# ScalarE's copies of the gate tiles: last or first in each round of the branches

## The chip, the cores and the metric

The kernel runs on one core of one Trainium2 chip. The metric is the device time of one launch in microseconds (us), the median over runs. TensorE (PE) does the matrix products and transposes, VectorE (DVE) and ScalarE (ACT) the element-wise work, GpSimd (POOL) a few products and small transfers, and SyncE (SP) issues nearly all transfers of weights. Each engine works off its own instructions in the order in which the program lists them; between engines there are semaphores only. All arithmetic is in 32-bit floats.

## The reference, cut to what matters

The model has two transformer layers with a mixture of experts and then a second block. What matters here is the mixer of the first two layers. It has three branches, and a gate for each:

```
proj = h @ w_in                                  # qa ka va | ub | qc kc vc | gates
y_a = diff_attention(qa, ka, va) @ w_proj_a      # 4 heads, two softmax maps each, 256 tokens
y_b = conformer_conv(ub) @ w_proj_b + b_proj_b   # 31 taps, layer norm, silu
y_c = stick_breaking(qc, kc, vc) @ w_proj_c      # 8 heads, log space
g   = sigmoid(gates)                             # 3 gates x 1024 columns
merged = g[0] * y_a + g[1] * y_b + g[2] * y_c
return merged @ w_out
```

After it come the router, which chooses 8 of 64 experts for each token, and the experts.

## The kernel before

**Stages.** Each layer runs projections, branches, merge, the start of the experts (norm, router, ranking), and the experts. Each engine has a generator for each stage (`pe_branches`, `act_branches`, `dve_branches`, ...), which issues that engine's instructions in program order. The kernel's author writes this order by hand.

**The order in the branches.** `side_by_side` (L1448) interleaves five streams on an engine. Each stream is a generator cut by PAUSE into segments. After a preamble (three segments of `first`, one of `stick`) it goes in rounds: in each round it takes one segment of every stream, in the order first, second, stick, conv, later. `first` works on heads 0 and 2 of the differential attention, `second` on heads 1 and 3, `stick` on the four pairs of stick-breaking heads, `conv` on the end of the convolution (mean, squares, norm), and `later` on gates 0 and 1: 16 tiles of 128 columns by 256 tokens. In round r (from 0) `first` is at its segment r+3, `second` at r, `stick` at r+1, `conv` and `later` at r. PE, ACT and DVE go by the same rounds, so that what one does in a round is ready for the next in a later one.

**The gate tiles.** On PE (`pe_beside`, L1477) tile k is a product of 8 matmuls at the end of round 2k (they show as 16 records on L270, `ps<-hT,ring`). All 16 tiles use PSUM bank 5, and each waits until ACT has copied the tile before it out. On ACT (`act_beside`, L1493) the copy of tile k (L1501) is in round 2k+1:

```
yield PAUSE
for br, kept in enumerate((K.gate_a, K.gate_b)):
    for k in range(8):
        K.ac.wait_ge(*(yield ("gate_kept_ps", l, br, k)))
        K.ac.activation(kept[:, k, :], K.ps["gate_kept_ps", l, br, k][:, 0:256], ACT.Copy)
        yield from pause(2)
```

The two sums of the convolution on PE (rounds 9 and 13) use bank 5 too, and so do their readers on ACT (L1421 in round 10, L1427 in round 14).

**What else ACT does in the odd rounds:**

| round | ACT, ahead of the copy | who needs it next |
|---|---|---|
| 1, 9, 17, 25 | stick: abs, exp, ln (L1367, L1370, L1373) | DVE L1396 in the round after, then PE L1343 two rounds after |
| 5, 21 | first: exp (L1270, two maps); second: copy of the turned map (L1274); stick: exp (L1377) | PE in round 6, 22: second's products L1237 (a bank that L1274 empties), stick's products with v (need L1377) |
| 7, 23 | stick: copy out (L1380) | eight rounds later |
| 11, 27 | second: copy of the turned map (L1274) | PE's product with v in the round after |
| 13, 29 | second: square (L1279); stick: exp (L1377) | PE in the round after: L1257, and stick's products with v |
| 15 | first: exp (L1270); second: ln and exp of the norm (L1284, L1287); stick: L1380 | DVE L1311 to L1318 and L1323 in round 16, and then PE's first product of the next head of `second` (L1237), whose bank is held until L1323 has read it |
| 31 | second: ln and exp of the norm (L1284, L1287); stick: L1380 | DVE L1323, and then the first product of the merge |
| 3, 19 | nothing | |

**The merge** (`pe_merge`, `act_merge`, `dve_merge`) begins on PE with the products of `oa` with w_proj_a. They wait for L1323 of heads 2 and 3.

**Loads.** SP issues the weights in one order through a ring of 11 units; a load waits until PE has done with the tiles that it overwrites. The loads of all but the first 6 experts wait for the ranking.

Of the kernel before, what the change touches and what calls it, by code (L numbers as in the profile page):

```python
# [239 lines left out]
def step(stream):  # L240

    got = None
    while True:
        try:
            key = stream.send(got)
        except StopIteration:
            return False
        if key == PAUSE:
            return True
        got = yield key  # L250


def pause(n):
    for _ in range(n):
        yield PAUSE
# [87 lines left out]
def C(K, name):  # L343
    o, n = CONST_COLS[name]
    return K.cst[:, o:o + n]
# [915 lines left out]
def act_diff(K, l, heads):  # L1261
    ac, M = K.ac, K.diff[heads[0]]
    s, st, at = M["s"], M["st"], M["at"]
    for hd in heads:
        for i in range(2):
            w = (i + 1) * P
            yield from pause(2)
            ac.wait_ge(*(yield ("d_neg", l, hd, i)))
            for mp in range(2):
                ac.activation(s[:, mp, 0:w], s[:, mp, 0:w], ACT.Exp, bias=st[:, 2 + mp:3 + mp],  # L1270
                              accum_out=st[:, 4 + mp:5 + mp]).then_inc(*K.act("d_exp", l, hd, i, mp))
            yield from pause(3)
            ac.wait_ge(*(yield ("d_turned", l, hd, i)))
            ac.activation(at[:, i:2 * i + 1, :], K.ps["d_turned", l, hd, i][:, 0:w].rearrange("p (k t) -> p k t", k=i + 1),  # L1274
                          ACT.Copy).then_inc(*K.act("d_at", l, hd, i))
            yield PAUSE
        yield PAUSE
        ac.wait_ge(*(yield ("d_pv", l, hd)))
        ac.activation(M["o"], K.ps["d_pv", l, hd][:, 0:256], ACT.Square).then_inc(*K.act("d_sq", l, hd))  # L1279
        yield from pause(2)  # L1280
        ac.wait_ge(*(yield ("d_ss", l, hd)))
        if hd != heads[0]:
            ac.wait_ge(*(yield ("d_oa", l, heads[0])))
        ac.activation(M["a"], K.ps["d_ss", l, hd][:, 0:256], ACT.Ln, bias=C(K, "eps"),  # L1284
                      scale=1.0 / P).then_inc(*K.act())
        ac.wait_ge(*K.act.all())
        ac.activation(M["a"], M["a"], ACT.Exp, scale=-0.5).then_inc(*K.act("d_rstd", l, hd))  # L1287
        yield PAUSE
# [70 lines left out]
def act_stick(K, l):  # L1359
    ac, z, e = K.ac, K.stick_z, K.stick_e  # L1360
    for c in range(4):
        yield from pause(2)
        for u in range(2):
            ac.wait_ge(*(yield ("s_z", l, c, u)))
            if c > 0:
                ac.wait_ge(*(yield ("s_pv", l, c - 1, u)))
            ac.activation(e[u], z[u], ACT.Abs).then_inc(*K.act("s_abs", l, c, u))  # L1367
        for u in range(2):
            ac.wait_ge(*K.ev["s_abs", l, c, u])
            ac.activation(e[u], e[u], ACT.Exp, scale=-1.0).then_inc(*K.act("s_exp", l, c, u))  # L1370
        for u in range(2):
            ac.wait_ge(*K.ev["s_exp", l, c, u])
            ac.activation(e[u], e[u], ACT.Ln, bias=K.ones[:, 0:1]).then_inc(*K.act("s_ln", l, c, u))  # L1373
        yield from pause(4)
        for u in range(2):
            ac.wait_ge(*(yield ("s_log", l, c, u)))
            ac.activation(e[u], z[u], ACT.Exp).then_inc(*K.act("s_a", l, c, u))  # L1377
        yield from pause(2)
        ac.wait_ge(*(yield ("s_pv", l, c, 1)))
        ac.activation(K.oc[:, c, :], K.ps["s_pv", l, c, 1][:, 0:256], ACT.Copy).then_inc(*K.act("s_oc", l, c))  # L1380
# [36 lines left out]
def act_conv(K, l):  # L1417
    ac = K.ac
    yield from pause(10)
    ac.wait_ge(*(yield ("c_sum", l)))  # L1420
    ac.activation(K.lnm, K.ps["c_sum", l][:, 0:256], ACT.Copy, scale=1.0 / 512).then_inc(*K.act("c_mean", l))  # L1421
    yield from pause(2)
    ac.wait_ge(*(yield ("c_centred", l)))
    ac.activation(K.ob, K.acc, ACT.Square).then_inc(*K.act("c_sq", l))
    yield from pause(2)
    ac.wait_ge(*(yield ("c_ss", l)))
    ac.activation(K.lnr, K.ps["c_ss", l][:, 0:256], ACT.Ln, bias=C(K, "eps"), scale=1.0 / 512).then_inc(*K.act())  # L1427
    ac.wait_ge(*K.act.all())
    ac.activation(K.lnr, K.lnr, ACT.Exp, scale=-0.5).then_inc(*K.act("c_rstd", l))
# [15 lines left out]
    yield PAUSE  # L1445


def side_by_side(first, second, stick, conv, later):  # L1448

    for f in (first, first, first, stick):  # L1450
        yield from step(f)
    streams = [first, second, stick, conv, later]
    while streams:
        for f in list(streams):
            if not (yield from step(f)):
                streams.remove(f)


def pe_branches(K, l):
    K.te.wait_ge(*(yield ("rope", l, 3)))  # L1460
    later = pe_beside(K, l)
    yield from side_by_side(pe_diff(K, l, (0, 2), (0, 1)), pe_diff(K, l, (1, 3), (2, 3)), pe_stick(K, l, 4, (6, 7)),
                            pe_conv(K, l, 5), later)


def act_branches(K, l):
    K.ac.wait_ge(*(yield ("rope", l, 3)))
    K.ac.preload_act_table_set(LN_EXP)
    later = act_beside(K, l)
    yield from side_by_side(act_diff(K, l, (0, 2)), act_diff(K, l, (1, 3)), act_stick(K, l), act_conv(K, l), later)  # L1470


def dve_branches(K, l):
    yield from side_by_side(dve_diff(K, l, (0, 2)), dve_diff(K, l, (1, 3)), dve_stick(K, l), dve_conv_end(K, l), pause(1))
# [18 lines left out]
def act_beside(K, l):  # L1493
    yield PAUSE
    for br, kept in enumerate((K.gate_a, K.gate_b)):
        if br == 1:
            for key in early_parts(l)[-2:]:
                K.ac.wait_ge(*(yield ("mod_kept", *key)))
        for k in range(8):
            K.ac.wait_ge(*(yield ("gate_kept_ps", l, br, k)))  # L1500
            K.ac.activation(kept[:, k, :], K.ps["gate_kept_ps", l, br, k][:, 0:256],  # L1501
                            ACT.Copy).then_inc(*K.act("gate_kept", l, br, k))
            yield from pause(2)
# [2064 lines left out]
def act_layer(K, l):  # L3568
    yield from act_projections(K, l)
    yield from act_branches(K, l)  # L3570
    yield from act_merge(K, l)
    yield from act_moe_start(K, l)
    yield from act_experts(K, l)
    yield from meet(K, K.ac, K.act, ("experts", l))
# [94 lines left out]
```

## Time and profile before

| | us |
|---|---|
| median of 3 runs | 2543.87 (2540.30 to 2548.76) |
| the profiled execution, own time | 2548.82 |
| its span | 2547.1 |
| PE busy | 2461.0 (97%) |
| DVE busy | 732.0 (29%) |
| ACT busy | 516.4 (20%) |
| DMA, mean of the span | 249 GB/s |

The profiled execution took 1.7 us more than its span, and 5 us (0.2%) more than the median. The branches of layer 0 lie at 172 to 263 us of the span, those of layer 1 at 1042 to 1133. In a row of the timeline the first number is the start, the second the duration, and the bracket at its end tells how long the engine had been idle and what ended that. A row of PE can begin up to 0.16 us ahead of the end of the row before it, as matmuls overlap; the starts of rows are compared with starts.

### The profile page before, as it was taken

The numbers are of one execution on the slowest core, as the hardware profiler recorded it, in microseconds if no ns is written. First come the engines' busy times: TensorE is split into PE (matmuls) and PEld (weight loads), VectorE is DVE, ScalarE is ACT, GpSimd is POOL, SyncE is SP. The second block draws the span as 40 slices with busy tenths as digits, with TensorE's granted clock in tenths as the row PEclk, the third lists the DMA queues.
The fourth block names the chain that finished last, engine by engine and source line by source line (L and its number), as shares of the span: only waits on it lengthen the run. The fifth ranks groups of instructions, "written<-read, shape, count | busy, mean of one in ns | idle before, by whom it ended". The sixth has DMA issues, their size and how long they took to land.

```text
span 2547.1 us, 30663 instructions
## 1 busy us (share of the span) xinstructions
PE 2461.0 (97%) x12219; PEld 1506.7 (59%) x12219; DVE 732.0 (29%) x2000; ACT 516.4 (20%) x1114; POOL 107.6 (4%) x150
## 2 busy tenths in 40 slices
PE   7999999999999899999999999999999999999998
PEld 4768785444444367687844544445546677664664
DVE  0484123121111116731321221111232322321154
ACT  2224211000000121351110000012222121211164
POOL 4010000000000001000000000000000000001110
PEclk9999999999999999999999999999999999999999
DMA  9862746999999998528489999998206211210310
GB/s 346 295 232 100 268 200 251 420 410 416 421 421 397 398 332 302 190 100 305 198 343 420 407 419 422 420 417 328 64 0 215 66 34 66 83 58 1 116 67 17
DMA packets 177177, 634.54 MB, mean 249 GB/s; under 512 B 13072, under 2 KB 47160, under 8 KB 127360
## 3 DMA queue, kind: packets, MB, share of 16 engines
q1 hardware_dynamic: 171296, 621.74, 62.7%
q0 software_dynamic: 5296, 10.71, 1.2%
q8 instruction: 101, 1.65, 0.3%
q14 instruction: 52, 0.43, 0.0%
q10 hardware_dynamic: 432, 0.01, 0.0%
HBM read 630.28 MB, written 3.52 MB: 249 GB/s over the span
## 4 chain that ended last, share of the span: by engine, by line
PE 89%; DMA 7%; ACT 1%; SPq 1%; DVE 1%; issue 1%; POOL 0%; ACTq 0%; DVEq 0%
PE ps L270 44%; PE ps L1933 12%; PE ps L1965 6%; PE ps L1978 6%; PE ps L1907 5%; DMA ar<-in_w 4%; PE ps L1544 2%; PE ps L634 2%; PE ps L2623 2%; PE ps L1022 1%; PE ps L3213 1%; DMA ring<-in_w_mod 1%; DMA ring<-in_w 1%; PE ps L1949 1%; SPq L526 1%; DMA cst<-in_w 1%
## 5 line engine op out<-in xcount | busy, mean ns | idle before, releaser
L270 PE MATMUL ps<-hT,ring 128*128 128x256 f32 (+2 forms) x2480 | 643.8, 416 | 5.1 <-ACT xT L1501 3.7
L270 PEld LDWEIGHTS ps<-hT,ring 128*128 128x128 f32 (+1 forms) x2480 | 463.1, 189 | 177.2 <-issue 118.1
L1933 PE MATMUL ps<-ring,ar 128*32 128x512 f32 (+2 forms) x1328 | 342.3, 605 | 23.7 <-DMA ar<-in_w 23.7
L1933 PE MATMUL ps<-ar 128*64 128x512 f32 (+2 forms) x720 | 286.1, 614 | 3.7 <-DMA ring<-in_w 3.7
L1933 PEld LDWEIGHTS ps<-ring,ar 128*32 128x32 f32 (+2 forms) x1328 | 103.2, 126 | 223.1 <-issue 220.8
L1978 PE MATMUL ps<-ar 128*128 128x512 f32 x400 | 184.8, 604 | 0.0
L1907 PEld LDWEIGHTS ps<-ar,hT 128*128 128x128 f32 x1344 | 154.8, 192 | 12.0 <-issue 11.7
L1907 PE MATMUL ps<-ar,hT 128*128 128x128 f32 x1344 | 161.2, 276 | 0.0
L270 PE MATMUL ps<-ring,hT 128*128 128x256 f32 (+1 forms) x640 | 156.5, 402 | 0.0
L270 PEld LDWEIGHTS ps<-ring,hT 128*128 128x128 f32 x640 | 120.9, 190 | 40.1 <-issue 25.9
L2249 DVE TENSOR_TENSOR ar<-ar,ps 128x256 f32<-128x256 f32 x50 | 21.1, 422 | 429.2 <-ACT ar L2098 417.5
L270 PE MATMUL ps<-ring,ar 128*128 128x512 f32 x320 | 139.8, 593 | 0.9 <-DVE ar L3442 0.9
L1978 PEld LDWEIGHTS ps<-ar 128*128 128x128 f32 x400 | 71.8, 189 | 111.9 <-issue 110.9
L1965 PE MATMUL ps<-ar 128*64 128x512 f32 (+1 forms) x272 | 126.6, 608 | 0.0
L2098 ACT ACTIVATE ar<-ps 128x256 f32<-128x256 f32 x50 | 19.2, 384 | 500.4 <-PE ps L1933 500.4
L1933 PEld LDWEIGHTS ps<-ar 128*64 128x64 f32 (+2 forms) x720 | 78.8, 128 | 44.5 <-issue 44.4
L270 PEld LDWEIGHTS ps<-ring,ar 128*128 128x128 f32 x320 | 60.3, 190 | 72.8 <-issue 70.7
L270 PE MATMUL ps<-ar,ring 128*128 128x256 f32 (+1 forms) x416 | 100.8, 400 | 1.9 <-DMA ring<-in_w_proj_b 1.9
L1159 DVE SCALAR_TENSOR_TENSOR ar<-ar,wdw 128x256 f32<-128x256 f32 x240 | 98.0, 483 | 0.0
L1965 PE MATMUL ps<-ring,ar 128*32 128x512 f32 (+2 forms) x256 | 93.6, 608 | 2.3 <-DMA cst<-in_w 2.3
L270 PEld LDWEIGHTS ps<-ar,ring 128*128 128x128 f32 x416 | 79.9, 192 | 20.9 <-issue 7.5
L1965 PE MATMUL ps<-xT,ar 128*64 128x512 f32 (+1 forms) x184 | 86.5, 614 | 0.0
(442 smaller groups left out, 2552.2 us busy)
## 6 DMA issues: line engine op xcount, KB each, us to landing
ring<-in_w SPq DMA_DIRECT2D x198, 1024.0 KB, 19.5
ar<-in_w SPq DMA_DIRECT2D x124, 1024.0 KB, 14.2
ring<-in_w_mod SPq DMA_DIRECT2D x36, 2048.0 KB, 10.8
ring<-in_w_in SPq DMA_DIRECT2D x28, 2048.0 KB, 14.8
ring<-in_ab_w_in SPq DMA_DIRECT2D x28, 1024.0 KB, 11.9
xT<-in_w SPq DMA_DIRECT2D x23, 1024.0 KB, 15.3
cst<-in_w SPq DMA_DIRECT2D x21, 1024.0 KB, 17.7
hT<-in_w SPq DMA_DIRECT2D x18, 1024.0 KB, 21.5
```

The lines of the kernel that those rows point to most:

```text
L270: ins = te.matmul(o, l, r, start=(first and i == 0), stop=(last and i == len(pairs) - 1), skip_group_check=lax)
L526: sp.dma_start(dst, src).then_inc(landed[k], 16)
L634: ins = te.matmul(b[32 * t:32 * t + 32, :], col(2 * t + s), w[:, 2 * t + s, :], start=(s == 0), stop=(s == 1))
L1022: ins = te.matmul(b[:, :], h[:, kk, i * P:(i + 1) * P], w[0][:, kk, :], start=(kk == 0), stop=(kk == 7))
L1159: ins = ve.scalar_tensor_tensor(K.acc[:, c, :], K.hpad[:, c, k:k + 256], tap, K.acc[:, c, :], ALU.mult, ALU.add)
L1544: ins = te.matmul(b[:, 0:256], w[kk // 4][:, kk % 4, k::8], K.merged[:, kk, :], start=(kk == 0), stop=(kk == 7))
L1907: ins = te.matmul(b[:, (k % 4) * P:(k % 4 + 1) * P], K.hx[:, i, k * P:(k + 1) * P], K.f_s[p % 2][:, i, :], start=(i == 0), stop=(i == 1))
L1933: ins = te.matmul(b[cols, :], K.x_b[:, kk, cols], weights_up(K, l, r)[:, :, kk, :], start=(kk == 0), stop=(kk == 7))
L1949: ins = te.transpose(b[:, j * P:(j + 1) * P], K.g_b[:, j::2], K.ident)
L1965: ins = te.matmul(b[cols, :], K.t_b[:, j * P + cols.start:j * P + cols.stop], weights_down(K, l, r, j, q), start=(j == 0), stop=(j == 1))
L1978: ins = te.matmul(K.banks[2 * i + q][:, :], K.wT[p % 2][:, i * P:(i + 1) * P], K.o_b[:, q * 512:(q + 1) * 512], start=False, stop=False, s ...
L2623: ins = te.matmul(b[:, cols], w[:, kk, c * P:(c + 1) * P], h[:, kk, cols], start=(kk == 0), stop=(kk == 7))
```

## The change

`side_by_side` gets a parameter that puts `later` at the head of the list of streams. Only ACT's call sets it; PE's and DVE's orders stay. The preamble stays as well. So in ACT's rounds 1, 3, ..., 31 the wait for gate tile k and its copy stand ahead of the work of `first`, `second`, `stick` and `conv`; in its even rounds `later` issues nothing, and the order is as it was. No instruction is added or removed.

```diff
-def side_by_side(first, second, stick, conv, later):
+def side_by_side(first, second, stick, conv, later, later_first=False):
 
     for f in (first, first, first, stick):
         yield from step(f)
-    streams = [first, second, stick, conv, later]
+    streams = [first, second, stick, conv]
+    streams.insert(0 if later_first else 4, later)
     while streams:
@@
-    yield from side_by_side(act_diff(K, l, (0, 2)), act_diff(K, l, (1, 3)), act_stick(K, l), act_conv(K, l), later)
+    yield from side_by_side(act_diff(K, l, (0, 2)), act_diff(K, l, (1, 3)), act_stick(K, l), act_conv(K, l), later, True)
```

## Rows read from the trace of the kernel before

**Rows 1.** Page, part 4: the chain that ended last, by engine.
```profile
PE 89%; DMA 7%; ACT 1%; SPq 1%; DVE 1%; issue 1%; POOL 0%; ACTq 0%; DVEq 0%
```

**Rows 2.** Windows: stretch and its length; busy by engine; PEclk, DMA share, GB/s.
```profile
172.00:263.00 91.00, 86.86 (x497) 72.95 (x494) 46.94 (x126) 39.70 (x110) 1.39 (x2) 1.00 0.37 133
396.00:895.00 499.00, 475.35 (x2816) 226.10 (x2814) 96.81 (x332) 44.90 (x86) 4.84 (x5) 0.98 0.99 403
```

**Rows 3.** Timeline of PE in the branches: gate products that waited for a copy.
```profile
179.51 3.72 PE L270 MATMUL ps<-hT,ring 128*128 128x256 f32 x16 [1.86 <-ACT xT L1501]
...
227.13 3.72 PE L270 MATMUL ps<-hT,ring 128*128 128x256 f32 x16 [0.45 <-ACT ar L1501]
...
1049.87 3.72 PE L270 MATMUL ps<-hT,ring 128*128 128x256 f32 x16 [1.84 <-ACT xT L1501]
```

**Rows 4.** Timeline of ACT, round 1: stick's six instructions, then the copy.
```profile
176.36 0.99 ACT L1367 ACTIVATE ar<-ar 128x384 f32<-128x384 f32 x2 [1.48 <-DVE ar L1391]
...
179.09 0.36 ACT L1501 ACTIVATE xT<-ps 128x256 f32<-128x256 f32 x1
```

**Rows 5.** Timeline of all engines, rounds 3 to 6.
```profile
184.23 0.35 DVE L1318 SCALAR_TENSOR_TENSOR ar<-ar 128x128 f32<-128x128 f32 x1
...
187.99 0.51 ACT L1270 ACTIVATE ar<-ar 128x256 f32<-128x256 f32 x1 [4.34 <-DVE ar L1308]
...
189.15 0.92 ACT L1377 ACTIVATE ar<-ar 128x384 f32<-128x384 f32 x2
...
189.97 1.14 PE L270 MATMUL ps<-ar 128*64 128x128 f32 x12
...
191.05 1.13 PE L270 MATMUL ps<-hT,ring 128*128 128x256 f32 x4
```

**Rows 6.** Timeline of all engines, rounds 8 to 10 (the last row is cut at 205).
```profile
195.78 3.72 PE L270 MATMUL ps<-hT,ring 128*128 128x256 f32 x16
...
201.69 1.99 PE L270 MATMUL ps<-ar,cst 128*128 128x256 f32 x8 [1.52 <-ACT xT L1501]
...
204.16 1.13 PE L270 MATMUL ps<-hT,ring 128*128 128x256 f32 x4 [0.26 <-ACT ar L1421]
```

**Rows 7.** Timeline of all engines, rounds 15 and 16.
```profile
217.55 0.38 ACT L1270 ACTIVATE ar<-ar 128x128 f32<-128x128 f32 x1
...
218.81 0.42 ACT L1287 ACTIVATE ar<-ar 128x256 f32<-128x256 f32 x1
...
219.67 0.48 DVE L1323 SCALAR_TENSOR_TENSOR ar<-ps,par,ar 128x256 f32<-128x256 f32 x1
...
221.88 0.38 ACT L1501 ACTIVATE xT<-ps 128x256 f32<-128x256 f32 x1 [2.38 <-PE ps L270]
...
222.86 1.35 PE L270 MATMUL ps<-hT,ring 128*128 128x256 f32 x5
```

**Rows 8.** Timeline of all engines, rounds 21 to 24.
```profile
237.07 0.38 ACT L1501 ACTIVATE ar<-ps 128x256 f32<-128x256 f32 x1 [1.76 <-PE ps L270]
...
238.67 3.72 PE L270 MATMUL ps<-hT,ring 128*128 128x256 f32 x16
...
239.21 0.17 DVE L1308 TENSOR_SCALAR ar<-ar 128x2 f32<-128x2 f32 x1
...
242.43 0.38 ACT L1501 ACTIVATE ar<-ps 128x256 f32<-128x256 f32 x1 [3.27 <-PE ps L270]
...
242.97 0.51 ACT L1270 ACTIVATE ar<-ar 128x256 f32<-128x256 f32 x1
```

**Rows 9.** Timeline of all engines, rounds 29 to 31 and the merge's first product.
```profile
257.84 0.38 ACT L1501 ACTIVATE ar<-ps 128x256 f32<-128x256 f32 x1 [2.25 <-PE ps L270]
...
258.27 0.47 ACT L1284 ACTIVATE ar<-ps,cst 128x256 f32<-128x256 f32 x1
...
259.24 3.72 PE L270 MATMUL ps<-hT,ring 128*128 128x256 f32 x16
...
262.80 1.46 PE L270 MATMUL ps<-ar,ring 128*128 128x256 f32 x6
```

## Prediction

> **What bounds the kernel now.** I read the page's chain first: PE carries 89% of it [rows 1]. Whatever delays PE's list of instructions, or closes a hole in it, moves the end, provided that nothing later gives the time back. Next the windows: in the branches PE is busy 86.9 of 91 us at a granted clock of 1.00, that is at 2.4 GHz, and DMA is at 0.37 of its time [rows 2]. So there are about 4.1 us of holes to gain in each layer, and no transfer bounds this stage. Then PE's own timeline, for the holes. Four in layer 0 end with a reader of bank 5: 1.86 us at 179.51 and 0.45 at 227.13 [rows 3], 1.52 at 201.69 and 0.26 at 204.16 [rows 6]. Layer 1 repeats the first to 0.02 us [rows 3], so I work out one layer and double it.
>
> Two of the holes are due to the order on ACT. In round 1 the copy of tile 0 stands behind stick's six instructions, 2.73 us from 176.36 to 179.09 [rows 4], while the tile was done at 177.5 (1.86 ahead of 179.51, less a short transpose). The same holds in round 9. The 0.45 is the bare turn of one bank: tile done, copy, next product; it stays.
>
> **What the move adds: a wait at the head of the round.** The copy of tile k waits for a product that PE begins at the end of round 2k and that takes 3.72 us. Behind it, on ACT's list, now stand all the head and stick instructions of round 2k+1. That ACT doesn't pass a waiting instruction can be seen in rounds 23 and 24: the inputs of the exp at 242.97 were ready at 239.38 (DVE's row at 239.21 plus 0.17), but the copy of tile 11 waited until 242.43, and the exp came 0.54 us after that [rows 8]. In rounds 5, 15, 21, 29 and 31 the order before has ACT do such work during the gate product. So I walk through the odd rounds, with T the start of a copy (0.02 to 0.04 us after its tile is done). The instruction behind a copy starts at T+0.28 (two copies take 0.54, from 242.43 to 242.97) [rows 8]; a product that waits for a copy begins 0.42 after the copy's start (179.09 to 179.51) [rows 3, 4].
>
> - Round 1: T = 177.66, so tile 1 begins at 178.08 and not at 179.51: a gain of 1.43. In round 4 PE's transpose needs DVE's L1318, which ends at 184.58 [rows 5]. DVE is full there with taps and doesn't move; PE arrives about 0.3 us early and waits. Gain so far 1.1.
> - Round 5: the exp of `first` began at 187.99 and stick's exps at 189.15, 1.16 later, for 0.92 [rows 5]; both were over before PE asked. Now: exp at T+0.28, stick's exps from T+1.44 to T+2.36. PE needs them for stick's products with v, 0.55 for each half (189.97 to 191.05) [rows 5], so tile 3 begins at T+3.0. Before it was at T+1.6, by round 21, where T can be read (237.07 to 238.67) [rows 8]. That is 1.4 lost against 1.1 gained: **+0.3** for rounds 1 to 6.
> - Round 9: here the copy goes ahead of stick's 2.73 us; PE's sum starts with no hole, but its reader L1421 comes behind stick and L1279 on ACT, at T+0.28+2.73+0.27, and tile 5 begins 0.44 later, at T+3.72. Before, T would have been 199.52 (195.78 plus 3.72) and tile 5 began at 204.16, T+4.64 [rows 6]: **-0.9** (not the 1.52 of the hole).
> - Rounds 3, 7, 11, 13, 17, 19, 23, 25, 27: what stands behind the copy is needed only after at least 2 us of other work on PE (in 13 the convolution's second sum of 1.99 us, the length of the first [rows 6]; in 17 and 25 a whole gate product). **0**. Without that cover round 13 would cost as round 29.
> - Round 15: from the first exp to the end of L1287 it is 1.68 us (217.55 to 219.23); DVE's L1323 takes 0.48 [rows 7]. Before it was over at 220.15, ahead of T = 221.88. Now L1323 ends at T+0.28+1.68+0.03+0.48 = T+2.47, about T+2.5. Only then has PE a bank for the next head of `second`, and tile 8 follows two small products later, 0.3 as an estimate from what lies between T and tile 8 now: T+2.8 against T+0.98 before (222.86) [rows 7]: **+1.8**.
> - Round 21: as round 5, with nothing gained ahead of it. Tile 11 at T+3.0 against T+1.6 [rows 8]: **+1.4**.
> - Round 29: the square is at T+0.28 for 0.38, as a copy, and stick's exps from T+0.56 to T+1.5. Tile 15 began at T+1.4 (257.84 to 259.24) [rows 9]; less two halves of 0.55 that leaves 0.3 for PE's L1257. Now L1257 can start at T+0.7, the halves follow at about T+1.1, when the first of stick's exps is done: tile 15 at T+2.2: **+0.8**.
> - Round 31: before, L1284 began at 258.27, while tile 15 was still to come; tile 15 ended at 262.96 and the merge went straight on [rows 9]. Now ln and exp follow its copy: T+0.28, 0.93 for both (0.47 [rows 9] and 0.42 [rows 7], with 0.04 between them), 0.48 for L1323: PE's first product of the merge at T+1.76. **+1.8**.
>
> Sum of a layer: 0.3 - 0.9 + 1.8 + 1.4 + 0.8 + 1.8 = **5.2 us slower**, both layers 10.4. The longest new hole, 1.8 us, is no longer than the one of 1.86 us that is there now, beside which the clock stayed at 1.00 [rows 2, 3], so I put the clock at nothing.
>
> **What gives it back.** Little that I see. SP's loads in the branches and the merge wait for PE to be done with the tiles that they overwrite, so they come later with PE. The experts' stage has DMA at 0.99, 403 GB/s [rows 2], so it is bound by its loads; but the stream of chosen experts starts with the ranking, which lies behind the merge and moves with it. Against its own time the profiled execution goes from 2548.8 to 2559.2; against the median, 2543.9 + 10.4 = **2554.3**.
>
> **Bounds of the sum.** The round-29 and round-31 terms can be 0.3 less each if ACT and PE overlap more than the rows show; rounds 15 and 21 0.2 either way; round 9 between -1.5 (the whole hole) and -0.5; the first term between 0 and +0.6, depending on how far DVE's taps hold PE. The low ends add up to 0 - 1.5 + 1.6 + 1.2 + 0.5 + 1.5 = 3.3, the high ones to 0.6 - 0.5 + 2.0 + 1.6 + 0.8 + 1.8 = 6.3; with all of them at an end at once unlikely I take 3.8 to 6.2 a layer, 7.6 to 12.4 in all: 2551.5 to 2556.3, and the runs before spread by -3.6 and +4.9 about their median.
>
> **Rivals.**
> - *Faster: the copy is what PE waits for.* The two holes close, nothing new opens: (1.86 - 0.44 + 1.52) x 2 = 5.9, 2538.0. This decides if ACT's work in the odd rounds has its inputs only after the gate product anyway. The Trainium skill, Perfetto Trace Analysis, section Optimization Strategy, says to find the gaps on the bounding engine, see which semaphore they wait for, and make those dependencies start sooner; by that rule the copy is to go first, and this time comes out. The holes at 179.51 and 201.69 agree with its first half. Against it are the rows where ACT's work began 4.3 and 4.7 us ahead of the end of the tile (217.55 against 221.88, 258.27 against 262.96) [rows 7, 9]. Chance 0.06.
> - *No change, by smaller stalls.* PE finds other work first in rounds 16 and 32: if the next head's products and the merge's don't wait for L1323, only 0.3 - 0.9 + 1.4 + 0.8 = 1.6 a layer is left, 3.2 in all: 2547.1. For it: I read these bank waits from the code, and no row of before shows PE waiting there. Chance 0.12.
> - *No change, absorbed later.* If the experts' loads run far enough ahead to be bound by something that the branches don't move, the 10 us vanish in the experts: about 2544 to 2547. For it DMA's 0.99 [rows 2]; against it the order of loads. Chance 0.10.
> - That the change does nothing is excluded: the copies move on ACT's list, and the waits with them.
>
> **How the numbers follow.** My forecast has 0.70, 2551.5 to 2556.3 from its bounds; 0.02 is left for something else. About 0.3% (7.6 us) is what a measurement of this kernel tells from no change; the line is at 2551.5, the low end of the forecast, and with the spread of runs about a tenth of that case counts as no change. Slower 0.62, same 0.32, faster 0.06. The range for 8 in 10 takes the forecast with the spread of runs and most of the two middle rivals: 2545 to 2561.
>
> **What would show it.** In the profile after: the gap before tile 1 down from 1.86 to about 0.45; none before the convolution's sum; new idle time of PE of about 1.5 us before L1237 in round 6 and 22 and in round 16 (releasers ACT L1274 or L1377, and DVE L1323), some 0.5 to 0.7 before L1257 in round 30, and 1.8 before the merge's first product; PE's idle time in the branches up from 4.1 to about 9 us a layer. The start of the experts should be 5 us later in layer 0 and 10 in layer 1. I am wrong if ACT's exps in rounds 5, 15 and 21 still start ahead of their tile's copy, or if the branches lengthen by 5 us and the experts end when they did.

## The result, and the profile after

The changed kernel takes 2563.48 us (median of 6 runs, 2560.53 to 2564.79) against 2544.73 for the kernel before (median of 6). The ratio of the series is 1.0065 (95% interval 1.0051 to 1.0079), a little less than the 1.0074 of the two medians. A second series gave 1.0060 (1.0042 to 1.0077). The forecast was slower, at 2554.3, and its range ended at 2561; the loss is some 15 to 19 us where I had 10.4.

PE is still the chain's main part. Two lines of the page of the kernel after, busy time by engine and the chain by engine:

```profile
PE 2469.2 (96%) x12219; PEld 1511.2 (59%) x12219; DVE 732.6 (29%) x2000; ACT 512.5 (20%) x1114; POOL 106.8 (4%) x150
...
PE 89%; DMA 6%; ACT 1%; DVE 1%; SPq 1%; issue 1%; POOL 0%; ACTq 0%; DVEq 0%
```

PE's busy time went up by 8 us although it has the same 12219 instructions: some matmuls took longer. Of these 8 us, 3.4 lie in two products of the branches, and they are the step that I had missed. I cut both timelines at the same instructions: the first matmul of the branches (171.96 and 171.71), the merge's first product (262.80 and 270.93), the router's first product, the first product of the experts, the norm of the next layer.

| stage | before, us | after, us |
|---|---|---|
| branches, layer 0 | 90.84 | 99.22 |
| merge and norm, layer 0 | 113.02 | 113.24 |
| router and ranking, layer 0 | 25.67 | 27.35 |
| experts, layer 0 | 493.83 | 490.06 |
| projections, layer 1 | 147.01 | 147.01 |
| branches, layer 1 | 90.82 | 99.21 |
| merge and norm, layer 1 | 120.12 | 118.48 |
| router and ranking, layer 1 | 25.66 | 27.25 |
| experts, layer 1 | 486.56 | 488.06 |
| rest, to the end of the span | 781.61 | 781.51 |

The branches alone lengthen by 8.38 + 8.39 = 16.8 us, and the span by 16.0. The router, the merge of layer 1 and the experts move both ways; further down it is seen that they do so from one execution to another, in kernels with the branches unchanged too. The first product of the experts starts 10.0 us later in layer 0 and 14.6 in layer 1, where I had 5 and 10.

PE's timeline of the branches of layer 0 after, the rows that ended a wait of over 0.3 us, two that follow one, and the convolution's sum at 200.49 (the last row is cut at 275). The copy stands on L1502 here, and on L1506 in the kernels of the experiments:

```profile
177.76 3.72 PE L270 MATMUL ps<-hT,ring 128*128 128x256 f32 x16 [0.36 <-ACT xT L1502]
...
184.47 0.30 PE L1244 MATMUL ps<-cst,ar 128*128 128x128 f32 x1 [0.37 <-DVE ar L1318]
...
189.84 0.70 PE L1237 MATMUL ps<-ar 64*128 64x256 f32 x2 [0.99 <-ACT ar L1274]
...
191.54 3.72 PE L270 MATMUL ps<-hT,ring 128*128 128x256 f32 x16
...
200.49 1.96 PE L270 MATMUL ps<-ar,cst 128*128 128x256 f32 x8
...
203.66 3.72 PE L270 MATMUL ps<-hT,ring 128*128 128x256 f32 x16 [0.99 <-ACT ar L1421]
...
223.96 0.49 PE L1237 MATMUL ps<-ar 64*128 64x128 f32 x4 [1.75 <-DVE ar L1323]
224.38 5.41 PE L270 MATMUL ps<-hT,ring 128*128 128x256 f32 x16
...
230.34 3.72 PE L270 MATMUL ps<-hT,ring 128*128 128x256 f32 x16 [0.45 <-ACT ar L1502]
...
241.85 0.70 PE L1237 MATMUL ps<-ar 64*128 64x256 f32 x2 [0.99 <-ACT ar L1274]
...
263.53 0.67 PE L1257 MATMUL ps<-ar,cst 128*128 128x256 f32 x2 [0.84 <-ACT ar L1279]
...
270.93 4.34 PE L270 MATMUL ps<-ar,ring 128*128 128x256 f32 x19 [2.00 <-DVE ar L1323]
```

These answer to [rows 3, 5, 6, 7 and 9]. The two holes of before that ended with a copy are gone (1.86 is now 0.36, and the sum of round 9 has no bracket). The 0.45 stays. Five new waits stand where the prediction named them, each with a releaser that it named: L1274 in rounds 6 and 22 (0.99, where I had about 1.5), L1323 in round 16 (1.75, where I had 1.5), L1279 in round 30 (0.84, where I had 0.5 to 0.7) and L1323 ahead of the merge (2.00, where I had 1.8). The 0.37 before PE's transpose at 184.47 and the 0.99 before tile 5, behind L1421, are in the prediction's working of rounds 1 and 9. And tile 8, at 224.38, takes 5.41 us where every other tile takes 3.62 or 3.72.

ACT in round 15 after (against [rows 7], where the exp ran at 217.55, ahead of its tile's copy at 221.88):

```profile
221.38 0.38 ACT L1502 ACTIVATE xT<-ps 128x256 f32<-128x256 f32 x1 [4.24 <-PE ps L270]
221.66 0.39 ACT L1270 ACTIVATE ar<-ar 128x128 f32<-128x128 f32 x1
...
222.92 0.42 ACT L1287 ACTIVATE ar<-ar 128x256 f32<-128x256 f32 x1
```

ACT sits 4.24 us at the head of the round, and the exp follows at T+0.28, as worked out.

The windows of the kernel after: the whole branches, the stretch of the hole, the stretch of tile 8, and the router's first product:

```profile
171.70:270.90 99.20, 90.44 (x496) 74.40 (x493) 46.92 (x127) 38.36 (x111) 1.38 (x2) 0.98 0.34 123
...
221.40:224.40 3.00, 1.25 (x13) 0.91 (x13) 1.77 (x7) 2.18 (x8) 0.00 (x0) 1.00 0.50 130
224.40:229.80 5.40, 5.40 (x19) 4.25 (x17) 1.50 (x5) 0.00 (x0) 0.00 (x0) 0.68 0.84 316
...
384.17:389.50 5.33, 5.33 (x17) 2.89 (x17) 2.08 (x6) 2.65 (x7) 0.00 (x0) 0.68 0.65 272
```

PE's idle time in the branches is 8.8 us (4.1 before [rows 2]). The granted clock is 1.00 through the hole and 0.68 on average in the 5.4 us of tile 8: PE ran for a part of it at the lower of its two levels, 1.2 GHz, and not at 2.4. Against the 3.72 us of the same product at full clock that costs 1.69 us.

### The profile page after: what moved, and what is told of

Its sections match the earlier page's. It is cut to its first block, busy times and chain, and to the rows that moved or that the text cites. A ratio compares the mean times of both kernels' runs of the same rounds, so it can differ in the third digit from the quotient of the medians.

```text
span 2563.1 us, 30663 instructions
## 1 busy us (share of the span) xinstructions
PE 2469.2 (96%) x12219; PEld 1511.2 (59%) x12219; DVE 732.6 (29%) x2000; ACT 512.5 (20%) x1114; POOL 106.8 (4%) x150
## 4 chain that ended last, share of the span: by engine, by line
PE 89%; DMA 6%; ACT 1%; DVE 1%; SPq 1%; issue 1%; POOL 0%; ACTq 0%; DVEq 0%
PE ps L270 43%; PE ps L1934 13%; PE ps L1966 6%; PE ps L1979 6%; PE ps L1908 5%; DMA ar<-in_w 4%; PE ps L1545 2%; PE ps L634 2%; PE ps L2624 2%; PE ps L1022 1%; PE ps L3214 1%; DMA ring<-in_w_mod 1%; PE ps L1950 1%; DMA ring<-in_w 1%; PE ps L3362 1%; DMA cst<-in_w 1%
```

## The experiments

Theory: the change costs what ACT's waits at the head of rounds 5, 15, 21, 29 and 31 hold back, and the hole of round 16 costs almost as much again in clock. Rivals: the longer tile 8 comes from the transfers beside it (DMA 0.84); the clock falls only after all the holes together; the gain of rounds 1 and 9 is real and could be had alone, in full (5.9 us) or in part. The length of the branches in the profile agrees to 0.1 us between executions of one kernel, as long as no clock falls in them, so it tells far more than the time.

**Rounds 1 and 9 only.** The order is now chosen by round; this edit serves all kernels with chosen rounds.

```diff
-def side_by_side(first, second, stick, conv, later):
+def side_by_side(first, second, stick, conv, later, early=()):
...
-    streams = [first, second, stick, conv, later]
+    streams, rounds = [first, second, stick, conv, later], 0
     while streams:
-        for f in list(streams):
+        order = list(streams)
+        if rounds in early and later in order:
+            order.remove(later)
+            order.insert(0, later)
+        for f in order:
             if not (yield from step(f)):
                 streams.remove(f)
+        rounds += 1
...
-... act_conv(K, l), later)
+... act_conv(K, l), later, (1, 9))
```

> The copy goes first on ScalarE in rounds 1 and 9 only, ahead of stick's six instructions; in all other rounds the order is that of the kernel before. Theory (the wait at the head of a round costs only where the work behind it is wanted soon after, and in these two rounds it is not): tile 1 1.5 us earlier, about 0.4 of it lost at L1318, nothing lost in round 6, tile 5 about 2 us earlier than before, and as much at the merge: 2.0 us a layer, 4.0 in all, 2540.7. Rival (the copy is what TensorE waits for, wherever it stands): the whole 1.4 + 1.5 of a layer, 5.9 in all, 2538.8. Second rival (any copy at the head of a round costs): no gain, 2544.7 or more.

Measured: 2543.61 us, ratio 0.9987 (0.9978 to 0.9997), branches 89.80 us in both layers: 1.04 shorter, not 2.0. PE's timeline of rounds 6 to 10:

```profile
188.77 0.70 PE L1237 MATMUL ps<-ar 64*128 64x256 f32 x2 [0.19 <-ACT ar L1274]
...
190.47 3.72 PE L270 MATMUL ps<-hT,ring 128*128 128x256 f32 x16
...
202.59 2.64 PE L270 MATMUL ps<-hT,ring 128*128 128x256 f32 x11 [0.98 <-ACT ar L1421]
```

Counted from the branches' first matmul, tile 2 comes at 12.90 (13.83 before), but tile 3 at 19.04 (19.09 before): PE now arrives early. It waits for L1274, which stands on ACT behind exps whose input comes from DVE (L1308), and DVE's L1308 starts 15.83 us after the branches' first matmul in both kernels. What round 1 gains is lost by round 6 even with nothing held back there. Round 9's gain stays, tile 5 at 31.16 against 32.20.

**Round 9 only** (`early` is `(9,)`).

> The copy goes first in round 9 only. Theory (from the branches of 89.80 us with rounds 1 and 9: what round 1 gains is gone by tile 3, which comes at 19.04 against 19.09, as VectorE and the exps of round 5 hold TensorE): the same 89.8 us, 2.1 less than before in all. Rival (the two rounds share the gain): 90.3 us. The time: 2544 to 2546, ratio 0.999.

Measured: ratio 0.9995 (0.9984 to 1.0005), branches 89.84 us in layer 0, tile 5 at 31.20. So round 9 alone makes the whole gain, and round 1 adds 0.04. In layer 1 they are 91.53, by one tile at the lower clock, behind the old hole of round 2, which left the clock alone the 13 other times that the profiles show it:

```profile
1046.63 5.41 PE L270 MATMUL ps<-hT,ring 128*128 128x256 f32 x16 [1.85 <-ACT xT L1506]
```

The profiled execution so gained 1.0 us in layer 0 and lost 0.7 in layer 1. The time can't be told from no change, but the 2 us expected (0.0008 of it) lie inside the interval as well.

**Round 15 only** (`early` is `(15,)`).

> The copy goes first in round 15 only. Both theories have TensorE wait about 1.8 us for L1323 in round 16. If the lower clock of tile 8 in the changed kernel comes from this hole, tile 8 takes 5.4 us and not 3.7 here too: 3.7 us a layer, 7.4 in all, 2552.1. If the clock falls only after all the holes of the changed kernel together, tile 8 takes 3.7: 2.0 a layer, 4.0 in all, 2548.7.

Measured: 2552.8 us, ratio 1.0020 (1.0009 to 1.0030), branches 94.54 and 94.53 us: +3.70, of which 2.01 by tile 8 and 1.69 in it.

```profile
224.54 0.49 PE L1237 MATMUL ps<-ar 64*128 64x128 f32 x4 [1.75 <-DVE ar L1323]
224.96 5.41 PE L270 MATMUL ps<-hT,ring 128*128 128x256 f32 x16
```

The fall of the clock comes with this hole alone. The other waits of the changed kernel aren't needed for it.

**Round 31 only** (`early` is `(31,)`).

> The copy goes first in round 31 only. The merge's first product waits 2.0 us for L1323: 2.2 us a layer, 4.4 in all, 2549.1. If the router's first product (L1679 in the changed kernel, 5.3 us there, 3.6 before) loses its clock only because of the holes in the branches' rounds 15 to 29, it takes 3.6 here; if it has to do with where this stage falls in time, it may take up to 5.3, 1.7 more a layer, up to 2552.5.

Measured: 2550.32 us, ratio 1.0013 (1.0003 to 1.0024), branches 93.00 us in both layers: +2.16.

```profile
265.24 14.05 PE L270 MATMUL ps<-ar,ring 128*128 128x256 f32 x64 [2.01 <-DVE ar L1323]
```

This hole is longer than that of round 16, and the 64 matmuls behind it run at full clock (14.05; at the lower clock they take 15.7, below). The router's product took 3.64 us in layer 0 and 5.33 in layer 1, in one execution and behind branches of equal length, so its clock isn't set by the order in the branches.

**Rounds 5 and 21 only** (`early` is `(5, 21)`).

> The copy goes first in rounds 5 and 21 only. Theory: each of the two makes TensorE wait for the second half of L1237 in the next round, 1.7 us later than before (tile 11 in the changed kernel came 1.7 later than its place, and I now take the same for tile 3): branches 3.3 to 3.4 us longer a layer, 6.7 in all, 2553.9. Rival (the prediction's sum: in round 5 the wait costs what the prediction had, 1.4, and in the changed kernel it used up a real gain of round 1): 2.8 a layer, 5.6 in all, 2552.8. The length of the branches in the profile tells them apart.

Measured: ratio 1.0008 (0.9996 to 1.0020), branches 92.50 us in both layers: +1.66, below both numbers. Tile 3 comes 1.67 late, but tile 5 is back at 32.18 (32.20 before), and only round 21 is left. Rounds 6 to 10:

```profile
191.39 0.70 PE L1237 MATMUL ps<-ar 64*128 64x256 f32 x2 [0.99 <-ACT ar L1274]
...
202.04 1.99 PE L270 MATMUL ps<-ar,cst 128*128 128x256 f32 x8
...
204.51 1.78 PE L270 MATMUL ps<-hT,ring 128*128 128x256 f32 x7 [0.26 <-ACT ar L1421]
```

The hole of 1.52 us ahead of the convolution's sum [rows 6] has swallowed the delay. The terms of rounds 1 to 9 don't add up one by one: with round 9 in its old order the sum waits for a copy that stands behind stick's work, and that work starts when DVE is ready (L1391 begins 26.00 us after the first matmul before, 25.98 here).

**Round 29 only** (`early` is `(29,)`, one execution).

> The copy goes first in round 29 only. Prediction's term 0.8 us; the changed kernel had 1.08 between tiles 14 and 15. If the terms of rounds 15 to 31 stand each for itself, the branches are 1.08 longer, 91.92 us, and tile 15 is the first that comes late. With 3.70 (round 15), 1.67 (21) and 2.17 (31), that would make up 8.62 of the changed kernel's 8.38, and leave -0.25 for rounds 1 to 13.

Measured: branches 91.84 us in both layers, +1.00; tile 15 is the only late one. The wait before L1257 is 0.75.

**All rounds but 5, 15, 21, 29 and 31.**

> The copy goes first in rounds 1, 3, 7, 9, 11, 13, 17, 19, 23, 25 and 27, and last in 5, 15, 21, 29 and 31. The prediction puts all of these but 1 and 9 at nothing. Then the branches are as long as with rounds 1 and 9 alone, 89.8 us a layer against 90.84 before, and the time is 2545. Rival (the waits at the head of rounds 11, 13, 17, 25 and 27 cost a little each, as what they hold back is wanted): 0.5 to 2 us a layer longer, 2546 to 2549.

Measured: 2544.53 us, ratio 0.9991 (0.9980 to 1.0003), branches 89.79 and 89.80 us, the same as with rounds 1 and 9. The rounds that the prediction put at nothing cost nothing. In round 17 a second wait moves ahead with the copy, one for `mod_kept` that `act_beside` has before the first tile of gate 1; neither the table of the rounds nor the prediction has it, and it costs nothing either.

**The hole filled.** The changed kernel, with work in the hole of round 16 whose result is not used:

```diff
-            yield from pause(2)
+            yield PAUSE
+            if (br, k) == (0, 7):
+                te.wait_ge(*(yield ("gate_kept", l, 0, 7)))
+                products(te, b[:, 0:256], [(K.ones, h[:, kk, :]) for kk in range(4)]).then_inc(*K.pe())
+            yield PAUSE
```

> The changed kernel, with four extra matmuls of 128x256 (1.8 us, into bank 5, their result is not used) at the end of TensorE's round 15 in each layer, where it would wait for L1323. If the clock falls because of the hole, tile 8 is back at 3.7 us, the extra work itself is hidden in the wait, and the time is 3.4 us below the changed kernel: 2560.1. If tile 8 is slow for another reason (transfers: DMA was at 0.84 there), it stays at 5.4 us and the time is that of the changed kernel or 0.2 more: 2563.5.

Measured: branches 97.65 us in both layers, 1.57 less than the changed kernel's, with tile 8 at full clock. The transfers beside it were no lighter, DMA 1.01 against 0.84:

```profile
222.12 1.99 PE L270 MATMUL ps<-hT,cst 128*128 128x256 f32 x8
224.05 0.49 PE L1237 MATMUL ps<-ar 64*128 64x128 f32 x4
224.47 3.72 PE L270 MATMUL ps<-hT,ring 128*128 128x256 f32 x16
...
224.50:228.10 3.60, 3.60 (x19) 3.06 (x17) 1.40 (x5) 0.00 (x0) 0.00 (x0) 1.00 1.01 374
```

So the hole, not DMA, took the clock. The time shows no gain: 2563.04 us, ratio 1.0068 (1.0052 to 1.0085). Both kernels ran again, side by side.

> The changed kernel once more, beside the filled one on the same chip. Branches 99.2 us a layer as in its first profile, tile 8 at 5.4 us in both layers. The router's first product: 5.3 us in both layers if it belongs to the change, 3.6 in one or both if it changes from execution to execution. Time 1.0065 of the kernel before.

> The changed kernel with the hole of round 16 filled by four extra matmuls, once more. The branches are 97.65 us a layer again, 1.6 less than the changed kernel's. If nothing later takes that back, the time is 3.2 us below the changed kernel of the same chip (ratio to the kernel before 0.0012 lower); if it is lost in the experts, whose stage is bound by transfers, the two are equal.

Measured: changed 2561.54 us, 1.0060 (1.0042 to 1.0077); filled 2562.8, 1.0060 (1.0045 to 1.0076). The gain of 3.2 us would be 0.0012, less than half the width of either interval, so the times can't tell it from none. The branches were as expected, 99.22 and 97.64 us in both layers. In the changed kernel tile 8 took 5.41 us in both layers again, and the router's product was at 3.64 us in both layers, after 5.33 and 5.22 in the first profile: it changes from execution to execution. In the filled kernel the merge's first product in layer 0 was at the lower clock for a part of its time:

```profile
269.67 15.74 PE L270 MATMUL ps<-ar,ring 128*128 128x256 f32 x64 [2.01 <-DVE ar L1323]
```

**Half filled** (`range(2)` in place of `range(4)`, one execution).

> The changed kernel with two extra matmuls (0.9 us) at the end of TensorE's round 15 in place of four, so that a hole of about 0.9 us is left ahead of tile 8 in place of 1.75. If the clock falls by the length of the whole hole, tile 8 is at 3.7 us in both layers and the branches are 97.65 us. If it falls because the 3.2 us between tiles 7 and 8 hold too little work even so, tile 8 stays at 5.4 and the branches at 99.3.

Measured: tile 8 at full clock in both layers, branches 97.54 us; the hole that is left is 0.69 us.

```profile
222.44 0.49 PE L1237 MATMUL ps<-ar 64*128 64x128 f32 x4 [0.69 <-DVE ar L1323]
222.86 3.72 PE L270 MATMUL ps<-hT,ring 128*128 128x256 f32 x16
```

The merge's first product took 15.74 us in both layers here. In the three profiles of filled kernels the hole before the merge cost the clock in 4 of 6 layers, and the one before the products with w_proj_b (they follow in the merge, and wait for a load in layer 1) in 2 of 3: two products of 1.7 us too much in each profile, which takes back the gain of the branches. In the three profiles of unfilled kernels that have the hole before the merge, both are at full clock throughout, 0 of 6 and 0 of 3. That is what three profiles of each kind show; that filling the hole is the reason is not shown, as the products with w_proj_b also lost the clock in both profiles of the kernel before.

**The kernel before, once more** (unchanged, one execution).

> The kernel before once more, for a second profile of it. Branches 90.84 and 90.82 us, tiles 1 and 8 at full clock in both layers. The router's first product, with its 2.23 us wait ahead of it, was at full clock twice in the first profile; in other kernels with the same wait it was at 5.3 us about as often. If that changes from execution to execution, it may take 5.3 us here in one layer or both, with the same branches. About 2545.

Measured: branches 90.81 and 90.83 us, tiles 1 and 8 at full clock; the router's product 5.33 us in layer 0 and 3.64 in layer 1.

## Why the prediction was wrong in size, point by point

The sign, the places and the releasers were right. Per layer, from the starts of the tiles counted from the branches' first matmul (before, after):

| step | predicted | measured | from |
|---|---|---|---|
| rounds 1 to 9 | 0.3 - 0.9 = -0.6 | -0.25 | tile 5: 32.20, 31.95 |
| round 15, the wait | +1.8 | +2.02 | tile 8: 50.90, 52.67 |
| round 16, tile 8's clock | 0 | +1.69 | tile 9: 55.17, 58.63 |
| round 21 | +1.4 | +1.67 | tile 11: 66.71, 71.84 |
| round 29 | +0.8 | +1.08 | tile 15: 87.28, 93.49 |
| round 31 | +1.8 | +2.17 | merge: 90.84, 99.22 |
| sum | +5.2 | +8.38 | |

1. **The step that failed is "I put the clock at nothing".** It rested on one hole of 1.86 us in the kernel before beside which the clock had stayed at 1.00. That was one place of the program, seen in two layers of one execution. The hole of round 16, 1.75 us and so no longer, took the clock in 6 of 6 layers. It makes 3.4 of the 6.4 us that are missing in the branches of the two layers. The same trace of the kernel before had a row that spoke against the step, the products with w_proj_b in layer 1, behind a hole of 1.90 us and at a mean clock of 0.89; the same 64 matmuls took 14.08 in layer 0, with no hole ahead:

```profile
1156.03 15.77 PE L270 MATMUL ps<-ar,ring 128*128 128x256 f32 x64 [1.90 <-DMA ring<-in_w_proj_b]
...
1156.03:1171.80 15.77, 15.77 (x68) 13.26 (x72) 6.36 (x14) 0.00 (x0) 2.39 (x3) 0.89 1.05 363
```

With it the prediction could have carried a rival: 1.7 us for each new hole of this size, up to 2 holes a layer. The Trainium skill, TensorE: Matmul & The Clock Gate, section HAM oscillation — how this bites in real kernels, describes a kernel whose waits for transfers, longer ones than any hole here, make each next burst of matmuls start at the low clock. The trace agrees at this hole, short as it is, in the 5.41 us of tile 8 against 3.72, but not at every hole: the 1.85 us ahead of tile 1 did it once in 14 times.

2. **Five terms were 0.2 to 0.4 too small each.** In rounds 5 and 21 the prediction had the wrong instruction as the last to arrive. In round 6 of the kernel after, L1237's second half starts at T+1.58 (T is 188.26), 0.06 after L1274, and occupies PE for 0.62 until 190.46; stick's products follow for 1.08, and tile 3 is at T+3.28. I had taken stick's exps as the last to arrive, and T+3.0. In round 16 PE takes 0.42 from L1237 to tile 8 where I had 0.3, and the wait ends 0.1 later. In round 30 L1257 starts at T+0.81 (T is 262.72) where I had T+0.7, and stick's products 0.60 after it where I had 0.4. In round 31 the merge's product is at T+1.97 (T is 268.96) where I had T+1.76, and the three numbers that I gave for it add up to 1.69 only: DVE's L1323 starts at T+1.23, about as expected, but 0.26 pass from its end to the product. The rest of that term is in the start to compare with: before, the merge began at 262.80, 0.16 ahead of the end of tile 15, and I had counted from the end. Without the clock the branches would still be 6.69 us a layer longer, where the high end of my bounds had 6.3: rounds 29 and 31 had no room upwards in it.

3. **Rounds 1 to 9 came out nearly right for a partly wrong reason.** The prediction had a real gain in round 1 that round 5 used up. The runs show that nothing of it reaches tile 3 even with round 5 untouched (19.04 against 19.09), and that round 5's delay alone is swallowed in round 9 (tile 5 at 32.18). Together they cost: tile 3 is 0.74 late (I had 0.3), the copy ahead in round 9 gives 0.99 back (I had 0.9), and -0.25 is left and not the -1.04 of rounds 1 and 9 alone.

4. **The zero terms held** (89.79 us with all of them), and so did the rigid shift: nothing of the branches' 16.8 us is given back in a way that the runs show. The experts went down by 3.8 us in one layer and up by 1.5 in the other; over all profiles of this study they lie between 487.3 and 493.8 us in layer 0, with the branches at any length. "Absorbed later" has no support, "smaller stalls" fell with the waits for L1323, and "faster" with the rest: the two holes that it counted are closed in the profile after, and new ones stand elsewhere.

5. **The range** was worked out from bounds that had the clock at nothing on both ends. With 3.4 us more the forecast would have been 2557.7, and with the small terms 2560.7. The median of 2563.48 is 2.8 us above that. This rest is not assigned; it is less than the spread of the runs of either kernel, and in the second series the medians are only 14.5 us apart.

What stays open: why the hole of round 16 always takes the clock and that of round 2, a tenth of a us longer, hardly ever. About 0.9 us of products on 64 rows lie between tile 7 and the hole, where a whole tile and a transpose lie ahead of the other; no run separates that. Nor is it shown that filling one hole makes the clock fall at a later one.

No kernel here is a clear improvement. The best is the one with rounds 1 and 9, at 0.9987 (0.9978 to 0.9997); the one with all rounds but five has the same branches and 0.9991 (0.9980 to 1.0003).

## What to carry to other kernels

An instruction whose input comes last in a round belongs last in that round's list: ahead of the others, its wait is paid by all that stands behind it on the engine, and then by whoever needs them. Before moving a wait forward, look for work of that engine that now runs during the wait (here exps that began 4.3 and 4.7 us ahead of the copy), and follow it to its next reader. And a new hole on TensorE as long as those that cost the clock here (1.75 to 2.23 us) is to be priced twice, with and without a fall of the clock behind it, even where an old hole of that length in the same kernel goes unpunished.

## What the runs showed of the hardware that I had not expected

The holes of over 1.5 us from the branches to the router, and how often the products after them were at the lower clock for a part of their time, over the profiles of all kernels here (two layers each, w_proj_b in layer 1 alone):

| hole of PE | us | at the lower clock, of all |
|---|---|---|
| before L1237 in round 16, for L1323 | 1.75 | 6 of 6 |
| before tile 1, for a copy | 1.85 | 1 of 14 |
| before the convolution's sum in round 9, for a copy | 1.52 | 0 of 10 |
| before the merge, for L1323 | 2.01 | 4 of 12 |
| before the products with w_proj_b, for the load | 1.8 to 2.0 | 4 of 14 |
| before the router's product, for the norm | 2.23 | 9 of 28 |

The price is nearly the same each time: 5.41 for 3.72, 5.22 to 5.33 for 3.64, 15.74 for 14.05, so 1.6 to 1.7 us. A hole of 0.69 us in round 16 left the clock alone in 2 of 2 layers. The length of a hole alone doesn't tell whether the clock falls, and for four of the six it changes from one execution to another, at 1.6 to 1.7 us each. The first profile of the kernel before had one such step in the merge of layer 1 (15.77 us for the products with w_proj_b) and none at the router; its second had one at each, and its span was 0.8 us shorter all the same, so these steps are not all by which a kernel's time moves.
